# Who adds the squares of an RMS norm, when GpSimd splits weights beside it, and in which order the last token tiles leave

### What does this kernel compute?

```
def rms_norm_2(x, g):
    xf = x.astype(jnp.float32)
    y = xf * lax.rsqrt(jnp.mean(xf * xf, axis=-1, keepdims=True) + NORM_EPS)
    return (y * g.astype(jnp.float32)).astype(x.dtype)

def swiglu(x, w_in, w_out):
    a, b = jnp.split(x @ w_in, 2, axis=-1)
    return (jax.nn.silu(a) * b) @ w_out

def hybrid_layer(h, ...):
    h = h + 0.5 * rms_norm_2(swiglu(rms_norm_2(h, g_ffn1_pre), w_ffn1_in, w_ffn1_out), g_ffn1_post)
    u = rms_norm_2(h, g_mix_pre)
...
    h = h + rms_norm_2(mixed, g_mix_post)
    h = h + 0.5 * rms_norm_2(swiglu(rms_norm_2(h, g_ffn2_pre), w_ffn2_in, w_ffn2_out), g_ffn2_post)
    return h
```

### Which lines change?

Five things change. (1) GpSimd waits until a norm's squares are added before it splits the next chunks: at the first feed-forward's start both chunks wait for norm 2, and the last three subtractions of the second also wait for the four block sums of h; after the first feed-forward two mixer chunks wait for norm 3, the third for norm 4. (2) `SQ_DENSE` goes from 2 to 0: in the norm ahead of the experts, those behind the first feed-forward and behind the mixer, and the last one, VectorE adds all eight squares and TensorE sums one tile instead of three. The norm ahead of the first feed-forward keeps 2 as `SQ_UNSORT`. (3) These norms, and that one, issue 8 fillers before TensorE waits for the added squares. (4) In `swiglu` the weight sums of the fourth chunk go ahead of the block sums that make the first unit's second factor. (5) At the end TensorE forms the lower halves of two token tiles, not four, before it sums the squares, and the rest tile by tile; its matmuls on the first two squares are gone.

```
--- before.py
+++ after.py
@@ -28,7 +28,8 @@
 
 P = 128
 D = 1024
-SQ_DENSE = 2
+SQ_DENSE = 0
+SQ_UNSORT = 2
 SQ_PACED = 5
 KT = D // P
 SEQ = 512
@@ -727,12 +728,12 @@
                     ins = pool.tensor_tensor(w_lo[:, s, cs], w_raw[:, s, cs], w_hi[:, s, cs].bitcast(F32), ALU.subtract)
                 ins.then_inc(split, 1)
 
-            def split_seven(c, s, more=0, sums=None):
+            def split_seven(c, s, more=0, blocks=None):
 
                 pool.wait_ge(wx_ready, seven_made(c) + 1 + more * 2)
                 split_chunk(c, s, more)
-                if sums is not None:
-                    pool.wait_ge(sqsum_ready, sums)
+                if blocks is not None:
+                    pool.wait_ge(t_ready, blocks)
                 pool.wait_ge(hix_done, seven_made(c) + 1 + more * 2)
                 for q in range(3):
                     ins = pool.tensor_tensor(wx_lo[s][:, q], wx_raw[s][:, q], wx_hi[s][:, q].bitcast(F32), ALU.subtract)
@@ -741,10 +742,12 @@
             def swiglu_splits(n):
 
                 c = FF_AT[n]
-                split_seven(c, c % RING, sums=2 if n == 0 else None)
+                if n == 0:
+                    pool.wait_ge(sqsum_ready, 2)
+                split_seven(c, c % RING)
                 if n == 1:
                     pool.wait_ge(sqsum_ready, 6)
-                split_seven(c + 1, (c + 1) % RING)
+                split_seven(c + 1, (c + 1) % RING, blocks=4 if n == 0 else None)
                 with pool.Fori(0, FF_UNITS - 1) as i:
                     split_seven(c + 2, (c + 2) % RING, i)
                     split_seven(c + 3, (c + 3) % RING, i)
@@ -767,11 +770,16 @@
                                pattern=[[1, P]], channel_multiplier=-1).then_inc(iota_ready, 1)
             swiglu_splits(0)
             mixer_at = FF_AT[0] + n_ff
-            rounds = (FF_AT[1] - mixer_at) // RING
+            pool.wait_ge(sqsum_ready, 3)
+            for c in range(mixer_at, mixer_at + RING):
+                if c == mixer_at + 2:
+                    pool.wait_ge(sqsum_ready, 4)
+                split_chunk(c, c % RING)
+            rounds = (FF_AT[1] - mixer_at) // RING - 1
             with pool.Fori(0, rounds) as i:
                 for s in range(RING):
-                    split_chunk(mixer_at + s, (mixer_at + s) % RING, i)
-            for c in range(mixer_at + RING * rounds, FF_AT[1]):
+                    split_chunk(mixer_at + RING + s, (mixer_at + s) % RING, i)
+            for c in range(mixer_at + RING * (rounds + 1), FF_AT[1]):
                 split_chunk(c, c % RING)
             swiglu_splits(1)
 
@@ -891,12 +899,13 @@
                 for _ in range(n):
                     mm(PS[:, s, 1, 0:P], ident[:, :], ident[:, :], start=True, stop=True)
 
-            def sum_squares(T, own):
+            def sum_squares(T, own, hold):
 
                 G, J = token_groups(T)
                 s = W.claim()
                 for k in range(own + 1):
                     if k == own:
+                        keep_clock(hold, s)
                         hcount["sum"] += 1
                         pe.wait_ge(sqsum_ready, hcount["sum"])
                     else:
@@ -913,9 +922,9 @@
                 pe.wait_ge(rs_ready, hcount["rs"])
                 spread_rms(0, T)
 
-            def norm(T, own, idle):
-
-                s = sum_squares(T, own)
+            def norm(T, own, hold, idle):
+
+                s = sum_squares(T, own, hold)
                 keep_clock(3, s)
                 spread_root(T)
                 keep_clock(idle, s)
@@ -1282,7 +1291,7 @@
             out_projection()
 
 
-            norm(SEQ, SQ_DENSE, 5)
+            norm(SEQ, SQ_DENSE, 8, 5)
 
             s = W.claim()
             for k in range(KT):
@@ -1447,10 +1456,10 @@
                 units_done["n"] += units
 
 
-            norm(TALL, SQ_DENSE, 20)
+            norm(TALL, SQ_UNSORT, 8, 20)
             swiglu(FF_UNITS, TALL)
-            norm(TALL, SQ_DENSE, 28)
-            norm(TALL, SQ_PACED, 20)
+            norm(TALL, SQ_DENSE, 8, 28)
+            norm(TALL, SQ_PACED, 0, 20)
             await_h(now=False)
             tok5 = [(META + P * t, P) for t in range(NTOK)] + [(0, META)]
             full, real = h_operands(0, TALL), h_operands(META, SEQ)
@@ -1564,8 +1573,9 @@
                 fox_step()
             merge(2, YH2, YL2, META)
             out_projection()
-            norm(SEQ, SQ_DENSE, 28)
-            norm(SEQ, SQ_PACED, 20)
+            norm(SEQ, SQ_DENSE, 8, 28)
+            norm(SEQ, SQ_PACED, 0, 20)
+
 
             def rows_of_residual(m):
 
@@ -1585,26 +1595,21 @@
             swiglu(FF_UNITS, SEQ, rows_of_residual)
             downs_at = W.g - KT
             s = W.claim()
-            for k in range(SQ_DENSE):
-                pe.wait_ge(sq_ready, hcount["sq"] + k + 1)
-                for j in range(NTOK):
-                    mm(PS[:, s, 0, j:j + 1], Hf[:, k, P * j:P * j + P], ones[:, 0:1], start=k == 0 and j == 0, stop=False,
-                       skip_group_check=True)
             pe.wait_ge(gain_diag_ready, 1)
             pe.wait_ge(rtok_ready, 2 * NTOK)
-            for k in range(4):
-                W.wait_released(downs_at + k)
-                for t in range(NTOK):
+            for t in range(2):
+                for k in range(4):
+                    W.wait_released(downs_at + k)
                     rows_of_y((s + 1 + t) % SLOTS, t, k)
             hcount["sum"] += 1
             pe.wait_ge(sqsum_ready, hcount["sum"])
             for j in range(NTOK):
-                ins = mm(PS[:, s, 0, j:j + 1], Hf[:, SQ_DENSE, P * j:P * j + P], ones[:, 0:1], start=False, stop=True,
+                ins = mm(PS[:, s, 0, j:j + 1], Hf[:, SQ_DENSE, P * j:P * j + P], ones[:, 0:1], start=j == 0, stop=True,
                          skip_group_check=True)
             W.made(ins)
             for t in range(NTOK):
                 slot = W.claim()
-                for k in range(4, KT):
+                for k in range(4 if t < 2 else 0, KT):
                     if t == 0:
                         W.wait_released(downs_at + k)
                     ins = rows_of_y(slot, t, k)
@@ -3058,8 +3063,8 @@
                     weight_sums(FF_AT[0])
                 if m == 4:
                     weight_sums(FF_AT[0] + 1)
-                if m > SQ_DENSE + 1:
-                    add_square(Hf, TALL, m - 1, SQ_DENSE)
+                if m > SQ_UNSORT + 1:
+                    add_square(Hf, TALL, m - 1, SQ_UNSORT)
             for b in range(1, 5):
                 W.wait_released(W.g - b)
 
@@ -3140,8 +3145,8 @@
 
                 gates()
                 weight_sums(at_ + 2)
+                weight_sums(at_ + 3)
                 block_sums(actf)
-                weight_sums(at_ + 3)
                 gated(0, 0)
                 gated(0, 1)
                 L.wait()
@@ -3186,7 +3191,7 @@
             L.wait()
             every = lambda k: R[:, k, 0:TALL]
             real = lambda k: R[:, k, META:TALL]
-            norm(TALL, every, c2(0), SQ_DENSE, split="blocks", while_summed=lambda: clear_y(TALL, 0, 4),
+            norm(TALL, every, c2(0), SQ_UNSORT, split="blocks", while_summed=lambda: clear_y(TALL, 0, 4),
                  while_spread=lambda: clear_y(TALL, 4, KT))
             swiglu(0, FF_UNITS, TALL)
             norm(TALL, lambda k: yacc[:, k, 0:TALL], lambda k: gain1[:, k:k + 1], SQ_DENSE, post=every)
@@ -3309,7 +3314,10 @@
                     weight_sums(FF_AT[1])
                 if m == 6:
                     weight_sums(FF_AT[1] + 1)
-                if m > SQ_DENSE + 1:
+                if m == 4:
+                    for k in range(SQ_DENSE + 1, 4):
+                        add_square(Hf, SEQ, k, SQ_DENSE)
+                if m > 4:
                     add_square(Hf, SEQ, m - 1, SQ_DENSE)
             for b in range(1, 5):
                 W.wait_released(W.g - b)
```

### Where does the old version spend its time?

One profiled execution on the slowest core, in us unless ns is written; L12 is line 12 of the kernel. 1 busy time (PEld: TensorE's weight loads), 2 busy tenths in 40 slices (PEclk: granted clock), 3 DMA queues, 4 the chain that ended last, 5 costly groups with the idle time before them and its releaser, 6 DMA issues.

```text
span 2166.8 us, 31293 instructions
## 1 busy us (share of the span) xinstructions
PE 2078.1 (96%) x12492; PEld 1777.2 (82%) x12492; DVE 1279.4 (59%) x1959; ACT 833.1 (38%) x1018; POOL 788.1 (36%) x595
## 2 busy tenths in 40 slices
PE   4999999999999999979999999999999998999998
PEld 4698787888767666669999999888878788999997
DVE  7375476555465656477677676332431358777775
ACT  7441255222345555344333333343332234333332
POOL 1341233444300000036556552221244435656660
PEclk7898999999989999979999998999999999999999
DMA  9122213555317999712322221111123212223321
GB/s 266 39 79 72 85 59 98 188 191 171 110 59 262 337 342 344 248 59 89 107 97 97 97 97 39 59 59 59 59 78 98 78 59 78 98 97 106 107 97 59
DMA packets 175760, 261.12 MB, mean 121 GB/s; under 512 B 12233, under 2 KB 140922, under 8 KB 175662
## 3 DMA queue, kind: packets, MB, share of 16 engines
q1 hardware_dynamic: 174126, 257.65, 35.8%
q10 hardware_dynamic: 1536, 2.10, 0.3%
HBM read 257.62 MB, written 2.11 MB: 120 GB/s over the span
## 4 chain that ended last, share of the span: by engine, by line
PE 86%; DVE 7%; ACT 4%; issue 1%; POOL 1%; DMA 1%; SPq 0%; DVEq 0%; POOLq 0%; ACTq 0%
PE PS L798 64%; PE PS L1355 7%; PE PS L1395 5%; PE PS L1524 1%; DVE Hf L2368 1%; ACT mod_early L1725 1%; PE PS L892 1%; PE PS L885 1%; DVE Hf L2338 1%; POOL w_lo L727 1%; PE PS L1328 1%; PE PS L1476 1%; DMA mod_early<-in_w_mod 1%; PE PS L905 1%; PE PS L1036 0%
## 5 line engine op out<-in xcount | busy, mean ns | idle before, releaser
L727 POOL TENSOR_TENSOR w_lo<-w_raw,w_hi 128x512 fp32r<-128x512 f32 x444 | 595.5, 1372 | 1287.0 <-ACT w_hi L1703 1265.0
L798 PE MATMUL PS<-HH,w_hi 128*128 128x512 f32 (+2 forms) x1408 | 471.3, 346 | 23.7 <-DVE HL L2291 7.9
L798 PE MATMUL PS<-HL,w_hi 128*128 128x512 f32 (+2 forms) x1408 | 467.3, 343 | 0.0
L798 PE MATMUL PS<-HH,w_lo 128*128 128x512 f32 (+2 forms) x1408 | 465.7, 342 | 0.0
L1703 ACT ACTIVATE w_hi<-w_raw 128x2048 fp32r<-128x2048 f32 x133 | 254.8, 1916 | 392.0 <-DVE w_raw L2329 147.9
L798 PEld LDWEIGHTS PS<-HH,w_hi 128*128 128x128 f32 x1408 | 264.0, 192 | 61.7 <-issue 21.3
L798 PEld LDWEIGHTS PS<-HH,w_lo 128*128 128x128 f32 x1408 | 263.9, 192 | 30.8
L798 PEld LDWEIGHTS PS<-HL,w_hi 128*128 128x128 f32 x1408 | 263.5, 192 | 30.0
L738 POOL TENSOR_TENSOR wx_lo<-wx_raw,wx_hi 128x512 fp32r<-128x512 f32 x132 | 190.0, 1467 | 6.5 <-DVE Hf L2338 6.5
L2867 DVE TENSOR_TENSOR m_lo<-m_raw,m_hi 128x2048 fp32r<-128x2048 f32 x56 | 128.5, 2297 | 76.8 <-ACT m_hi L2030 76.6
L3129 DVE TENSOR_TENSOR yacc<-yacc,PS 128x528 f32<-128x528 f32 (+1 forms) x176 | 117.8, 691 | 49.4 <-PE PS L798 48.6
(11 more groups left out here) (498 smaller groups left out, 4087.1 us busy)
## 6 DMA issues: line engine op xcount, KB each, us to landing
w_raw<-in_w_in SPq DMA_DIRECT2D x49, 1024.0 KB, 5.1
w_raw<-in_w_ffn_in SPq DMA_DIRECT2D x44, 1024.0 KB, 4.8
m_raw<-in_w_exp_gate SPq DMA_DIRECT2D x56, 512.0 KB, 4.3
m_raw<-in_w_exp_up SPq DMA_DIRECT2D x56, 512.0 KB, 5.4
m_raw<-in_w_exp_down SPq DMA_DIRECT2D x56, 512.0 KB, 4.8
w_raw<-in_w_ffn_out SPq DMA_DIRECT2D x22, 1024.0 KB, 4.8
mod_late<-in_w_mod SPq DMA_DIRECT2D x16, 1024.0 KB, 5.2
mod_early<-in_w_mod SPq DMA_DIRECT2D x8, 1024.0 KB, 11.9
```

The source lines that it names most:

```text
L727: ins = pool.tensor_tensor(w_lo[:, s, cs], w_raw[:, s, cs], w_hi[:, s, cs].bitcast(F32), ALU.subtract)
L798: ins = mm(o, l, r, **k)
```

### How fast was the old version?

| | |
|---|---|
| median of three runs | 2161.84 us (2158.42 to 2165.49) |
| the profiled execution | 2168.82 us, span 2166.8 us |
| busy share of the span, TensorE / VectorE / ScalarE / GpSimd | 96% / 59% / 38% / 36% |
| share of the chain that ended last, TensorE / VectorE / ScalarE / GpSimd | 86% / 7% / 4% / 1% |

### What happened to the run time?

Change in run time: -0.23%.

The changed kernel takes 2161.68 us (median of 20 runs, 2153.3 to 2166.23); the kernel before, run beside it on the same chips, takes 2166.76 us (20 runs, 2158.42 to 2174.29). The ratio is 0.9977, with a 95% interval of 0.9966 to 0.9987: faster by 0.23%, about 5.1 us (2166.76 less 2161.68), where 10.8 had been forecast. That lies within 0.3%, the case to which the prediction gave a chance of 0.19.

A forecast was written before the change was run, and what follows sets the result against it. TensorE was taken to bound most of the span, waiting at feed-forward boundaries for VectorE, ScalarE and GpSimd. Terms of -2, -3, -3, 0 and about -2.8 summed to -10.8 us, giving 2151 us, range 2143 to 2158.

The forecast's parts named there:

- the case to which the prediction gave a chance of 0.19: Whole kernel: the changed time lies within 0.3% of the kernel before; chance 0.19, against faster 0.77 and slower 0.04.
- the forecast's way to the other side: Fillers overrun the dense norms' sums; GpSimd, started late, limits both feed-forward starts, slowing VectorE: about 2170 us; slower 0.04.
- Weight sums ahead of the first feed-forward: Before the first feed-forward: holding GpSimd gives back about 3.6 us, its last three subtractions return 1.6; net -2 us.
- The moved weight sums inside the feed-forwards: Inside each feed-forward: GpSimd's 2.58 us idle time goes, but sums collide with the split before; -1.5 twice, -3 us.
- The norm behind the first feed-forward: After the first feed-forward: of 7.3 us of slowed additions, eight fillers of some 4 us become the limit; -3 us.
- The other dense norms: Other dense norms: more additions on VectorE and fewer matmuls, but also fillers; 0.
- The end: Kernel's end: eight matmuls of 1.68 us vanish, half of 3.68 us moves behind the sum; about -2.8 us.
- The sum: All boundaries together: the terms add up to -10.8 us.

### Why was the prediction only half right?

The main cause of the outcome: there are gains, but the two that were counted on from holding GpSimd, at the first feed-forward's start and at its end, were wholly or mostly taken back right behind the place where they arise. At the start GpSimd's delayed work fell on VectorE's work on the blocks of h, which grew from 14.5 to 19.2 us; at the end VectorE's first addition waited 3.07 us for a late square. So the kernel won 5.1 us where 10.8 had been forecast. With ScalarE's rounding moved behind the norm's root the kernel took 2153.44 us (ratio to the kernel before 0.9949, interval 0.9932 to 0.9966), and with GpSimd's second chunk moved behind the blocks of h 2154.21 us (0.9958, 0.9939 to 0.9976), where the change alone reached 0.9977 (0.9966 to 0.9987). These intervals touch or overlap; it is the traces that show the two causes. Of the forecast's way to the other side one part came true: GpSimd, started late, slowed VectorE, though at the first feed-forward's start only. The fillers did not overrun the sums.

- **Weight sums ahead of the first feed-forward: the saving was right, the return was mis-sized.** The prediction took 3.6 us of quicker weight sums and 1.6 us given back by GpSimd's later subtractions, net -2. The sums did shrink (1.67 to 0.69 us for the one looked at), and the feed-forward's first product came 4.3 us earlier behind the experts' last product. But not only the three last subtractions of GpSimd moved: the second chunk's whole split moved onto VectorE's work on the blocks of h, which grew from 14.5 to 19.2 us. That term measured 4.7 us, not 1.6, and the last low part was ready 33.6 us behind the experts before the change and 33.7 after it. The 1.6 had been given without a row. With GpSimd's second chunk moved behind all blocks, their work took 12.9 us: that shows the collision to be the cause. The trace shows the slowing only where VectorE reads two tensors of SBUF beside GpSimd; the eight scalings that read PSUM and SBUF take 5.49 us beside GpSimd at the first feed-forward's start, and took 5.49 with GpSimd idle behind that feed-forward before the change. The Trainium skill, SBUF — State Buffer, section "SBUF: two separate sides", says that VectorE and GpSimd share a pair of ports under an exclusive lock, which a VectorE operation takes when it has two SBUF inputs and GpSimd reads SBUF too; by that rule one operation waits out the other, and the trace agrees (1.25 us of VectorE becomes 2.33 beside subtractions of GpSimd of 1.27, which themselves become 2.29).
- **The moved weight sums inside the feed-forwards: the size was nearly right.** Forecast -1.5 at each. GpSimd's idle time of 2.58 us did go, but TensorE paid for it: the sums now run beside GpSimd's split (up to 1.77 us each, not 0.69) ahead of the block sums that free PSUM for TensorE, which waits 1.8 us ahead of the third chunk. With the sums put back it did not wait there, but 2.2 us ahead of the first feed-forward's fourth chunk and 1.1 us more within it. There the sums put back cost 1.2 us against an execution of the moved ones with a like granted clock; against the profiled execution of the changed kernel itself the two came level, as its clock fell to half ahead of that place. At the second feed-forward the sums put back cost 0.6 to 1.5 us, by the execution they are compared with. The whole gain there was 2.05 us, of which a part is again the clock: in the execution before the change it stood at half from 8.6 to 12.0 us behind that feed-forward's first product. These are single executions.
- **The norm behind the first feed-forward: this step failed, by a misread chain.** The prediction took 7.3 us between TensorE's last product and the sum over partitions, of which 3 were to go. The chain of the kernel before left TensorE at 1326.43 because from there on VectorE's evacuations were what it followed; TensorE went on to 1330.82, and the real distance was 2.9 us. The held GpSimd did gain, but earlier: the last unit's low parts took 1.32 us, not 2.87, and the feed-forward ended 2.8 us sooner. TensorE waited 0.47 us for them instead of 2.02, and the granted clock, which had been at half from 1317.3 to 1320.7 right behind the longer wait, stayed at full speed. Then 2.0 us were lost, as the sum started 4.9 us behind the last product: VectorE's queue now comes to its first addition earlier, and stands there 3.07 us for a square that ScalarE makes only after rounding the first mixer chunk. With two squares left to TensorE the distance was 3.5 us, with the rounding moved and all seven additions kept 2.4, against 4.9: the late square is the cause. Of the 4 us that the fillers were to take they took 1.95.
- **The other dense norms: forecast 0, measured -2.35 ahead of the experts.** The eight fillers had been costed at 0.5 us each, taken from three fillers that took 1.49 us at half clock (at 1335.11 in the trace of the kernel before); at full clock the eight take 1.95 us together and never delayed the sum of the changed kernel. In the norm ahead of the experts they kept the granted clock at 1.00, where it had been 0.68 and 0.63 in the two stretches before, and the way to the router went from 9.39 to 7.04 us; without fillers it is 9.40 again. Ahead of the second feed-forward 0.7 us were won (31.23 to 30.52), but executions with the same code there lie between 29.76 and 31.92, so that this gain is not shown.
- **The end: right in kind, a little smaller.** Forecast -2.8, measured -2.03: TensorE reaches the row products 0.87 us before the residual's rows are there, which the sum had left out.
- **The sum.** In the stretches that the change touches the profiled execution is 9.0 us shorter. That this is not far from 10.8 is partly luck, as it is made up of other terms: -0.9 at the first feed-forward's start, -2.8 and +1.9 around its end, -2.35 and -0.7 in the other norms, -2.05 at the second feed-forward's start, -2.0 at the end. Single terms go with the clock: the +1.9 became +3.1 to +4.7 in three other executions with the same code, of which the late sum is 2.0 to 2.1 in all four, while the clock stood at half speed for 17.1 us of that stretch in the first and 20.5 to 23.9 in the others (17.1 before the change). Averaged over all profiled executions with the same code in a stretch, these stretches come to -8.9 against the one execution of the kernel before. The two stretches that the change does not touch took 3.15 us back in the profiled pair; 1.97 of them lie ahead of the first block's last projection product, where the clock stood at half for 78.5 us and not 71.7. So the two spans differ by 5.9 us, near the 5.1 of the medians, whose interval reaches from 2.8 to 7.4. Only profiled executions show stretches, so whether the 20 runs lose those 3 to 4 us in the untouched stretches too stays open. Of the miss in absolute time another 4.9 us are the base: the forecast started from the 2161.84 us of three runs, and 20 runs of the same kernel gave 2166.76.

### What carries over to other kernels?

A piece of the chain that ends on an engine does not say that the engine's work ends there: look up its last instruction in the timeline before the distance to the next event is counted as free. When an engine is held back to relieve another, follow its delayed work to the place where it lands, and move it behind the next stretch of the other engine as well. In an in-order queue an addition that is moved forward is only as early as its operand: here the rounding in front of the squares, not the number of additions, decided. And before a stretch of two profiled executions is compared, compare the granted clock in it: here two level times hid a difference of 1.2 us.

### What did the runs show of the hardware?

- When VectorE's 128x1056 operations with two SBUF inputs (1.25 us alone) met GpSimd's 128x512 subtractions (1.27 us alone), both usually slowed to about 2.3 us an operation, turn by turn. It can also go one way: in the kernel with the eight fillers left out VectorE's last low parts kept 1.25 us each, and one subtraction of GpSimd was recorded with 5.74 us. The same instructions of these two engines thus had two outcomes, and the blocks took 14.9 us instead of 19.2; there they also began 1.2 us later behind the experts' last product, and what decided is not shown.
- The granted clock falls at other places in executions whose code is the same up to there: between 570 and 580 us, ahead of all that was changed, it was 1.00 in the kernel before and 0.88 in the changed one, with TensorE busy throughout in both. The first projection's end, the same work of TensorE in eight executions, came between 606.6 and 614.0 us, and in the order of the time that the clock had stood at half up to there: 61.4 us in the two earliest, 64.9 in the next three, 71.7 in two, 78.5 in the latest.
